# Two fp32r products in place of one float32 product for the sums of squares in the mixers' inputs

**Profiler page.** The page is one execution under the profiler, slowest core; times in us unless marked ns, Lnnn a source line. Parts: engine busy times, 40 slices in busy tenths (PEclk is TensorE's granted clock), DMA queues, the critical chain, the costliest instruction groups (busy, mean ns, idle before and its releaser), DMA issues.

```text
span 3251.2 us, 41194 instructions
## 1 busy us (share of the span) xinstructions
PE 3167.4 (97%) x15279; PEld 2610.0 (80%) x15279; DVE 1786.2 (55%) x2676; ACT 1301.0 (40%) x1857; POOL 210.3 (6%) x240
## 2 busy tenths in 40 slices
PE   8999998999999999999999999999999999999998
PEld 6779976888888888876788888888888678888887
DVE  7467696455543555346765555355553576655532
ACT  4237765243332333223365333333332425633332
POOL 1011100010000000011201000100000021010001
PEclk9999999999999999999999999999999999999999
DMA  5340033333333333332322333333333322233332
GB/s 136 88 139 5 1 91 104 97 88 100 97 91 104 95 92 99 92 113 71 68 50 73 93 98 92 101 97 92 101 89 93 103 62 50 67 91 103 90 96 67
DMA packets 519800, 282.79 MB, mean 87 GB/s; under 512 B 39659, under 2 KB 510543, under 8 KB 519410
## 3 DMA queue, kind: packets, MB, share of 16 engines
q1 hardware_dynamic: 513154, 262.77, 29.0%
q0 software_dynamic: 5152, 17.53, 1.8%
q10 hardware_dynamic: 1360, 0.66, 0.1%
HBM read 268.29 MB, written 4.24 MB: 84 GB/s over the span
## 4 chain that ended last, share of the span: by engine, by line
PE 90%; DVE 7%; ACT 2%; issue 1%; DMA 0%; DVEq 0%; POOL 0%; ACTq 0%; POOLq 0%
PE bank L388 25%; PE bank L390 24%; PE bank L389 24%; PE bank L984 5%; PE bank L965 4%; PE bank L973 3%; PE bank L2485 1%; DVE wlo L364 1%; PE bank L2457 1%; DVE xc L1974 0%; PE bank L412 0%; PE bank L414 0%; PE bank L413 0%; PE bank L2470 0%; ACT prob L1014 0%
## 5 line engine op out<-in xcount | busy, mean ns | idle before, releaser
L388 PE MATMUL bank<-hhi,whi 128*128 128x512 f32 (+1 forms) x2440 | 977.5, 401 | 13.7 <-DVE wlo L364 10.3
L390 PE MATMUL bank<-hlo,whi 128*128 128x512 f32 (+1 forms) x2440 | 953.7, 391 | 0.0
L389 PE MATMUL bank<-hhi,wlo 128*128 128x512 f32 (+1 forms) x2440 | 953.2, 391 | 0.0
L364 DVE TENSOR_TENSOR wlo<-raw,whi 128x1024 fp32r<-128x1024 f32 x485 | 608.2, 1257 | 540.2 <-ACT whi L357 531.4
L357 ACT CAST whi<-raw 128x1024 fp32r<-128x1024 f32 x485 | 505.3, 1047 | 404.2 <-PE bank L390 393.8
L388 PEld LDWEIGHTS bank<-hhi,whi 128*128 128x128 f32 (+1 forms) x2440 | 459.4, 188 | 128.9 <-issue 21.0
L389 PEld LDWEIGHTS bank<-hhi,wlo 128*128 128x128 f32 (+1 forms) x2440 | 459.2, 188 | 106.8 <-issue 12.3
L390 PEld LDWEIGHTS bank<-hlo,whi 128*128 128x128 f32 (+1 forms) x2440 | 458.8, 188 | 98.0
L388 PE MATMUL bank<-uhi,whi 128*128 128x512 f32 x880 | 343.0, 390 | 0.0
L389 PE MATMUL bank<-uhi,wlo 128*128 128x512 f32 x880 | 342.5, 389 | 0.0
L390 PE MATMUL bank<-ulo,whi 128*128 128x512 f32 x880 | 342.4, 389 | 0.0
(11 more groups left out here) (457 smaller groups left out, 3696.2 us busy)
## 6 DMA issues: line engine op xcount, KB each, us to landing
raw<-in_ffn_w_gate SPq DMA_DIRECT2D x88, 512.0 KB, 3.8
raw<-in_ffn_w_up SPq DMA_DIRECT2D x88, 512.0 KB, 3.7
raw<-in_w_in SPq DMA_DIRECT2D x78, 512.0 KB, 3.7
raw<-in_ffn_w_down SPq DMA_DIRECT2D x64, 512.0 KB, 3.8
raw<-in_w_out SPq DMA_DIRECT2D x24, 512.0 KB, 3.9
raw<-in_ffn_w_down SPq DMA_DIRECT2D x32, 384.0 KB, 3.4
raw<-in_w_gate SPq DMA_DIRECT2D x22, 512.0 KB, 3.9
raw<-in_w_up SPq DMA_DIRECT2D x22, 512.0 KB, 3.6
```

What stands on the lines that cost most here:

```text
L364: k.nc.vector.tensor_tensor(k.wlo[:, slot, :], k.raw[:, slot, :], k.whi[:, slot, :].bitcast(F32), ALU.subtract)\
L388: mm(out, whi, hi(kc), start=start and i == 0, stop=False)
L389: mm(out, wlo, hi(kc), start=False, stop=False)
L390: last = mm(out, whi, lo(kc), start=False, stop=stop and i == kcs - 1)
```

**Starting point.**

- median of three (lowest to highest): 3249.89 us (3248.97 to 3253.82)
- profiled execution: time, span: 3252.99 us, 3251.2 us
- PE busy: 3167.4 us (97%)
- DVE busy: 1786.2 us (55%)
- ACT busy: 1301.0 us (40%)
- POOL busy: 210.3 us (6%)
- chain that ended last, by engine: PE 90%, DVE 7%, ACT 2%
- sums of squares (L2485) in the trace: 88 PE instructions, two for each of 44 float32 products

**Task.**

```python
def rms_norm(x, g):  # on the last axis, in float32
    return x * lax.rsqrt(jnp.mean(x * x, axis=-1, keepdims=True) + EPS) * g

q = rms_norm(p[:, :, 0], q_norm)   # 64, 32, 64 or 96 channels a head, by mixer
k = rms_norm(p[:, :, 1], k_norm)
c_q, c_kv = rms_norm(c_q, q_lat_norm), rms_norm(c_kv, kv_lat_norm)   # 256 and 128 channels
```

**Modification.** ACT copies each square, rounded to fp32r, into `sqhi` (two buffers); POOL subtracts that from the square into `sqlo` (one buffer); PE sums both parts with two fp32r products. The 1/96 of the latent heads moves from the table to the scale of the root. POOL's work for items 17 to 21 stands between its products with the cosines.

```diff
-        into[:MD, i, i] = 1.0 / MD
+        into[:MD, i, i] = 1.0
...
+    sqhi, sqlo = sb("sqhi", [P, 2, T], F32R), sb("sqlo", [P, T], F32R)
...
-                nc.tensor.matmul(sums_bank[:, :], table, k.sq[0:rows, i % 2, :], start=i in firsts, stop=i in lasts)\
-                    .then_inc(*k.sq_used.up())
+                nc.tensor.matmul(sums_bank[:, :], table, sqhi[0:rows, i % 2, :], start=i in firsts, stop=False)
+                nc.tensor.matmul(sums_bank[:, :], table, sqlo[0:rows, :], start=False,
+                                 stop=i in lasts).then_inc(*k.sq_used.up())
...
         def square(i, src):
             if i >= 2:
                 act.wait_ge(*k.sq_used.at(i - 1))
-            nc.scalar.activation(k.sq[0:MD if 7 <= i < 15 else P, i % 2, :], src, ACT.Square).then_inc(*k.sq_ready.up())
+            sq = k.sq[0:sq_rows(i), i % 2, :]
+            nc.scalar.activation(sq, src, ACT.Square).then_inc(*k.sq_made.up())
+            act.wait_ge(*k.sq_made.at(i + 1))
+            nc.scalar.copy(sqhi[0:sq_rows(i), i % 2, :], sq).then_inc(*k.sq_high.up())
...
-                                     bias=k.eps[0:NORM2_HEADS, 0:1])\
+                                     bias=k.eps[0:NORM2_HEADS, 0:1], scale=1.0 / MD if g == 2 else 1.0)\
...
+        def low_squares(i):
+            pool.wait_ge(*k.sq_high.at(i + 1))
+            if i >= 1:
+                pool.wait_ge(*k.sq_used.at(i))
+            sq = k.sq[0:sq_rows(i), i % 2, :]
+            nc.gpsimd.tensor_tensor(sqlo[0:sq_rows(i), :], sq, sqhi[0:sq_rows(i), i % 2, :].bitcast(F32), ALU.subtract)\
+                .then_inc(*k.sq_ready.up())
+
+        for i in range(15):
+            low_squares(i)
         pool.wait_ge(k.units_done.sem, n0 + UKV + 1)
...
         pool.wait_ge(*tables_ready)
+        low_squares(15)
+        low_squares(16)
         for r in range(8):
             cosine(r)
+            if r in (0, 1, 3, 5, 7):
+                low_squares(17 + (0, 1, 3, 5, 7).index(r))
```

More of the change, by code:

```diff
@@ L2361, in mixer_inputs @@
     KR, UQ, UKV, VALUES, UNITS = 7, 8, 9, 17, 22
-    into, back = sb("into2", [P, 14 + PAD, NORM2_HEADS]), sb("back2", [P, 14, P], F32R)
-    intom, backm = sb("intom", [P, 8 + PAD, NORM2_HEADS]), sb("backm", [P, 8, P], F32R)
+    into, back = sb("into2", [P, 14 + PAD, NORM2_HEADS], F32R), sb("back2", [P, 14, P], F32R)
+    intom, backm = sb("intom", [P, 8 + PAD, NORM2_HEADS], F32R), sb("backm", [P, 8, P], F32R)
+    sqhi, sqlo = sb("sqhi", [P, 2, T], F32R), sb("sqlo", [P, T], F32R)
     scales = [sb("rparts", [P, T], F32R) for _ in range(2)]
@@ L2374, in _ @@
     def _(pool):
-        pool.dma_start(into[:, :, :], k.consts["into2"]).then_inc(*k.into_landed.up(by=16))
+        pool.dma_start(into[:, :, :], k.consts["into2"].bitcast(F32R)).then_inc(*k.into_landed.up(by=16))
         for v in (vB, vD):
@@ L2378, in _ @@
         pool.dma_start(back[:, :, :], k.consts["back2"].bitcast(F32R)).then_inc(*k.stage_landed.up(by=16))
-        pool.dma_start(intom[:, :, :], k.consts["intom"]).then_inc(*k.stage_landed.up(by=16))
+        pool.dma_start(intom[:, :, :], k.consts["intom"].bitcast(F32R)).then_inc(*k.stage_landed.up(by=16))
         pool.dma_start(backm[:, :, :], k.consts["backm"].bitcast(F32R)).then_inc(*k.stage_landed.up(by=16))
@@ L2440, in mixer_inputs @@
              20: (k.tiles_turned.sem, t0 + 6), 21: (k.tiles_turned.sem, t0 + 9)}
+    sq_rows = lambda i: MD if 7 <= i < 15 else P
     latent_done = lambda i: k.lat_done.at(i + 1 - i // 4) if i % 4 < 3 else (k.units_done.sem, n0 + UQ + i // 4 + 1)
@@ L2918, in build @@
         k.into_landed = signal("into_landed")
+        k.sq_made, k.sq_high = signal("sq_made"), signal("sq_high")
         k.gate_kept, k.gate_scaled, k.gates_loaded = (signal(n) for n in ("gate_kept", "gate_scaled", "gates_loaded"))
```

**Effect.** The kernel now needs 0.56% more time.

The changed kernel takes 3271.72 us (median of four, 3269.41 to 3272.34) against 3251.86 us of the kernel before in the same comparison: a ratio of 1.0056 (95% interval 1.0043 to 1.0068), 19.9 us slower.

The account below looks back on a forecast made before the run. TensorE, 97% busy, was taken to bound the kernel. Per layer -5.2 + 1.7 + 0.7 + 6.1 = 3.3 us, twice 6.6, plus 1.5 for stalls' delays elsewhere, gave 3258 us, range 3248 to 3269.

Parts of the forecast that it names:

- The direction (slower): Whole kernel: the change makes it slower, chance 0.57, against 0.31 for the same and 0.12 for faster.
- Each sum 0.4 us shorter: TensorE's 44 sums: two fp32r products of 0.46 us replace 0.86 us, in all 18 us off the path.
- The first item waits 2.1 us more: First item's sum, already waited for 3.27 us: about 2.1 us more wait for copy and subtraction, against 0.4 gained.
- 0.7 us for the copy ahead of the first root: First root on ScalarE stands behind one more copy, and TensorE's first spread waits for it: about 0.7 us.
- following the four pairs, I get about 6 us more a layer: Eight latent items, in series through one buffer of low parts: about 6 us more a layer, shorter sums included.
- 1.3 + 0.46 + 0.4 us an item: Latent items in series: about 1.3 us for GpSimd's subtraction, 0.46 for TensorE's two products, 0.4 for handovers.
- The 1.5 us that the prediction added for what stalls delay elsewhere: Whole kernel: 1.5 us added to the two layers' 6.6 us for what the stalls delay elsewhere.
- GpSimd's subtractions mostly fit under the products: Latent pairs: subtractions hidden under products between them cost nothing; kernel takes about 3240 us; chance of faster 0.12.

**Why the prediction was wrong.**

The main cause of the 19.9 us is the eight latent items of each layer. Their sums follow right behind their squares, so the new copy on ScalarE and the new subtraction on GpSimd stand in series with TensorE, which waits 7.3 us a layer for them where it waited for nothing, and runs part of the products behind the waits at its lower clock. In both layers the stretch around these items takes 11.0 us longer than before. With these eight items alone put back to the float32 product, the other fourteen left as changed, the kernel took 3251.2 us, 0.9993 of the time before (0.9983 to 1.0003).

- The direction (slower) and the place were right, the size was not: 3258 us forecast, up to 3269 thought likely, 3271.7 measured.
- "Each sum 0.4 us shorter": right. Two fp32r products take 0.46 us where the float32 one took 0.86, and the trace after gains 0.37 to 0.42 us on the one before at nearly every sum that has a unit of distance. The sum right ahead of the first root loses its gain again, since TensorE then waits that much longer for the root; at the last group's root 0.2 us are lost in the same way.
- "The first item waits 2.1 us more": right, 5.41 us where it was 3.27. The size is partly luck: two things end there nearly together, ScalarE's copy (1438.10) and GpSimd's issue of seven loads (1438.26), and the sum left out the second. By these times an earlier copy alone would not have shortened the wait.
- "0.7 us for the copy ahead of the first root": right, the copy moves the root by 0.65 us; with the 0.4 us that the sum ahead of it gained, that is a wait of 2.0 us ahead of the first product with the root (the first spread) where it was 0.9. Missed was that the root of the latent items also stands behind a copy, that of the next unit's square: a wait of 0.65 us at a later spread, also there when the latent items are back in float32.
- The step that failed: "following the four pairs, I get about 6 us more a layer" for the eight latent items, whose sums come two to a slot. It measured 11.0, the same in both layers of two traces of the changed kernel. The mechanism was right: GpSimd and TensorE hand the one buffer of low parts back and forth, at 1.3 + 0.46 + 0.4 us an item by the prediction, and 2.17 us measured. The 11.0 us fall into three parts. With TensorE kept busy through the waits, and so at full clock, the stretch up to the transposes behind the eight items grows by 7.3 us (25.14 against 17.82 before), so that the walk through the pairs was about 1 us short. The wait at the later spread adds 0.65. The low clock adds the other 3.0.
- Left out of the sum was that clock. Behind the waits of the latent items the unit's products run 0.43 us apart instead of 0.23, at 1.2 in place of 2.4 GHz; with the waits filled by products without use, the clock stays at 1.00 (0.87 without) and the stretch is 3.0 us a layer shorter. The 1.5 us that the prediction added for what stalls delay elsewhere should have been some 6 us for both layers from this alone. The Trainium skill, TensorE: Matmul & The Clock Gate, section "What's actually happening", gives the two levels and says that idleness brings the lower. The traces agree on both: 0.87 with the waits, 1.00 with them filled, and the waits of the latent items were of 1.3 to 1.6 us each. The trace before had rows that show the cost: the products behind the first item's wait also ran 0.43 us apart.
- What the clock costs the whole kernel is less certain. Filling all long waits of the stage took 5.2 us off the median (3266.0 against 3271.2 us, whose ratios' intervals overlap a little); filling the latent ones alone took nothing off (3272.5 us), though its stretch was shorter. Ahead of the latent items of the first layer, what the low clock cost varied by about 3 us between two executions of one and the same kernel.
- "GpSimd's subtractions mostly fit under the products", the way to the other side: they don't. Five of eight sums wait for them. Without them at the latent items the kernel took 3258.5 us, some 13 us less. Without the copies as well, and with float32 sums there, it took 3251.2 us, another 7 us less, although the sums of those items are then some 6.4 us longer in both layers together (16 times 0.4). So ScalarE's copies cost about as much as GpSimd's step. With a second buffer for the low parts the stretch around the latent items was 5.8 us longer than before instead of 11.0: about half of its loss was the single buffer. The kernel's time fell less clearly (3265.9 us, its interval overlaps that of the changed kernel).

**What to carry to other kernels.**

Work moved off the bounding engine is paid back wherever that engine consumes the result at once: before splitting an operand for a cheaper product, list for each use how far the producer runs ahead, and leave the uses without distance as they are. Two engines that hand one buffer back and forth run at the sum of their times (here 2.17 us an item); price that, and then add the clock that TensorE loses behind the waits (here 3.0 us a layer). Price each engine of a new chain by itself: here the copy cost about as much as the subtraction behind it. A gain on an item that ends in front of a wait is no gain.

**What the runs showed of the hardware.**

- The low clock behind one and the same wait lasts differently from one execution to the next: in two traces of the unaltered changed kernel the stretch ahead of the latent items cost 0.2 and 3.15 us in the first layer. At the latent items it repeated within 0.1 us.
- Products without use, put into waits, kept the granted clock at 1.00 where it was 0.87 and 0.93 without them. The median of a kernel with 104 products more was 5.2 us lower than without them (3266.0 against 3271.2 us); the intervals overlap a little.
- Issuing a DMA takes GpSimd about 0.52 us (issues at 1435.08, 1435.60 and 1436.12 in the trace after). Seven loads in a row kept it for 3.7 us (1434.56 to 1438.26); its first subtraction stood behind them and began 0.16 us after ScalarE's copy had ended.
- VectorE's splits of the weights took 1.47 to 1.60 us instead of 1.23 where a subtraction of GpSimd's ran beside them, ahead of the latent items (trace after: a split of 1.49 us from 1443.58, a subtraction from 1442.67 to 1443.98). In the latent stretch they took 1.22 to 1.23 us up to the transposes, so this is no part of the loss there.
